# Loading and adding the expert results at the end of a hybrid MoE trunk: two queues, one engine

## The diff under test

SP loads the first expert's rows of the three tiles, and ScalarE's own queue loads the second expert's rows, two transfers a tile on each queue. GpSimd's additions and the semaphore `xf_pool` are gone. VectorE does the three operations over all 2048 columns.

```diff
--- before.py
+++ after.py
@@ -239,8 +239,8 @@
         h2_stored = [sem(f"h2_stored{j}") for j in range(3)]
         mod2_in, mod2T, wr_prod, wr_ready, x1Tp, x1T_out, lgp = map(sem, ("mod2_in", "mod2T", "wr_prod", "wr_ready", "x1Tp", "x1T_out", "lgp"))
 
-        gexp, gexp_in, mask_ready, rankp, tables, xf_ready, xf_pool = map(
-            sem, ("gexp", "gexp_in", "mask_ready", "rankp", "tables", "xf_ready", "xf_pool"))
+        gexp, gexp_in, mask_ready, rankp, tables, xf_ready = map(
+            sem, ("gexp", "gexp_in", "mask_ready", "rankp", "tables", "xf_ready"))
         Pm_ready, info, idx_ready, Xe_in, XTp, XeT_v, XeT_s = map(
             sem, ("Pm_ready", "info", "idx_ready", "Xe_in", "XTp", "XeT_v", "XeT_s"))
         sil_out, hid_ready, HTp, hidT_ready, Ye_v, Ye_s, iout_ready, scattered, routed = map(
@@ -265,15 +265,14 @@
             return 4 * (3 - c // 4) + c % 4
 
         ACT_TILES = (2, 5, 7, 10, 13, 15)
-        POOL_COLS = 768
-
-        def add_rows(eng, step, j, cols):
-
-            n = NT[j]
-            r0, r1, xj = yrow[0:n, 2 * j, cols], yrow[0:n, 2 * j + 1, cols], x1[0:n, j, cols]
-            step(eng.tensor_tensor(r0, r0, r1, ALU.add))
-            step(eng.tensor_tensor(r0, r0, g2b[0:n, STREAM[j], cols], ALU.mult))
-            return eng.tensor_tensor(xj, xj, r0, ALU.add)
+        ye_rows = ye_d.rearrange("(r h) (k n) -> r h k n", h=2, k=2)
+
+        def load_result(eng, j, c):
+
+            r = c * TOK + OFF[j]
+            for h in range(2):
+                eng.dma_start(yrow[0:NT[j], 2 * j + c, :].rearrange("q (k h n) -> q h k n", k=2, h=2)[:, h],
+                              ye_rows[r:r + NT[j], h]).then_inc(x_in[j], 16)
 
         def by_t(a, out=False):
 
@@ -387,13 +386,8 @@
 
 
             sp.wait_ge(routed, 1)
-            ye_rows = ye_d.rearrange("(r h) (k n) -> r h k n", h=2, k=2)
             for j in range(3):
-                for c in range(2):
-                    r = c * TOK + OFF[j]
-                    for h in range(2):
-                        sp.dma_start(yrow[0:NT[j], 2 * j + c, :].rearrange("q (k h n) -> q h k n", k=2, h=2)[:, h],
-                                     ye_rows[r:r + NT[j], h]).then_inc(x_in[j], 16)
+                load_result(sp, j, 0)
             for j in range(3):
                 n = NT[j]
                 dst = y_prompt[0, OFF[j]:OFF[j] + n, :] if j < 2 else y_sample[0]
@@ -555,10 +549,6 @@
                     pool.sem_inc(Ye_free, 1)
             pool.wait_ge(Xe_in, 16 * NE * passes + 32)
             pool.sem_inc(routed, 1)
-            pool.wait_ge(tail_in, 48)
-            for j in range(3):
-                pool.wait_ge(x_in[j], 80)
-                add_rows(pool, step, j, slice(0, POOL_COLS)).then_inc(xf_pool, 1)
             pool.wait_ge(cs_stored, 32)
 
 
@@ -787,10 +777,12 @@
                     for k in (1, 3):
                         act.activation(Ye[:, k * N:k * N + N], PB[2 + k][:, :], ACT.Copy).then_inc(Ye_s, 1)
 
+            act.wait_ge(routed, 1)
+            for j in range(3):
+                load_result(act, j, 1)
             for j in range(3):
                 n = NT[j]
                 act.wait_ge(xf_ready, j + 1)
-                act.wait_ge(xf_pool, j + 1)
                 act.activation(yrow[0:n, 2 * j + 1, :], x1[0:n, j, :], ACT.Square, accum_out=st[0:n, 80 + j:81 + j]).then_inc(fsq, 1)
                 act.wait_ge(fvar, j + 1)
                 act.activation(st[0:n, 86 + j:87 + j], st[0:n, 83 + j:84 + j], ACT.Sqrt).then_inc(fstd, 1)
@@ -1647,7 +1639,11 @@
             dve.wait_ge(tail_in, 48)
             for j in range(3):
                 dve.wait_ge(x_in[j], 80)
-                add_rows(V, step, j, slice(POOL_COLS, D)).then_inc(xf_ready, 1)
+                n = NT[j]
+                r0, r1, xj = yrow[0:n, 2 * j, :], yrow[0:n, 2 * j + 1, :], x1[0:n, j, :]
+                step(V.tensor_tensor(r0, r0, r1, ALU.add))
+                step(V.tensor_tensor(r0, r0, g2b[0:n, STREAM[j], :], ALU.mult))
+                V.tensor_tensor(xj, xj, r0, ALU.add).then_inc(xf_ready, 1)
                 if j:
                     finish(j - 1)
             finish(2)
```

## The computation

```
x = x + gate2 * hier_moe(h, ...)          # two expert results for each token, already weighted
y = x * rsqrt(mean(x * x) + EPS) * final_norm_g
```

## Baseline

| | us |
|---|---|
| median of the runs | 1430.35 |
| the profiled execution, its own time | 1430.36 |
| its span in the trace | 1428.3 |
| TensorE busy | 1198.2 (84%) |
| VectorE busy | 310.4 (22%) |
| ScalarE busy | 200.8 (14%) |
| GpSimd busy | 116.0 (8%) |

### One profiled run, no edit

The page is one execution under the profiler, slowest core; times in us unless marked ns, Lnnn a source line. Parts: engine busy times, 40 slices in busy tenths (PEclk is TensorE's granted clock), DMA queues, the critical chain, the costliest instruction groups (busy, mean ns, idle before and its releaser), DMA issues.

```text
span 1428.3 us, 16027 instructions
## 1 busy us (share of the span) xinstructions
PE 1198.2 (84%) x6320; PEld 643.5 (45%) x6321; DVE 310.4 (22%) x623; ACT 200.8 (14%) x385; POOL 116.0 (8%) x129
## 2 busy tenths in 40 slices
PE   2678999999999999999992299999988788778740
PEld 0225565565545445545542244444544444444420
DVE  0101222131122224120018500111111211111128
ACT  2001111012021222100012100010111111111102
POOL 2010000000000002000005100000000000000016
PEclk8778999989999999999995599999999999999975
DMA  9997787737557529642530468877999999999953
GB/s 333 421 350 279 282 336 291 278 143 294 232 197 281 230 73 357 225 189 77 226 118 33 177 247 305 308 276 296 378 413 412 414 412 402 393 412 412 425 204 105
DMA packets 71717, 401.09 MB, mean 281 GB/s; under 512 B 6489, under 2 KB 6713, under 8 KB 39645
## 3 DMA queue, kind: packets, MB, share of 16 engines
q1 hardware_dynamic: 63216, 368.59, 66.0%
q0 software_dynamic: 6944, 23.99, 5.1%
q10 hardware_dynamic: 1520, 7.98, 1.4%
HBM read 394.85 MB, written 17.22 MB: 288 GB/s over the span
## 4 chain that ended last, share of the span: by engine, by line
PE 65%; DMA 26%; DVE 6%; issue 1%; ACT 1%; SPq 0%; POOLq 0%; DVEq 0%
DMA arena<-in_w_up_dram 20%; PE bank L817 20%; PE bank L896 10%; PE bank L1163 8%; PE bank L823 5%; DMA arena<-in_w_ada_dram 5%; PE bank L810 5%; PE bank L1160 5%; PE bank L1186 4%; PE bank L914 1%; PE bank L1183 1%; DMA arena<-expert_rows 1%; PE bank L840 1%; DVE arena L1480 1%; DVE arena L1481 1%
## 5 line engine op out<-in xcount | busy, mean ns | idle before, releaser
L817 PE MATMUL bank<-arena 128*128 128x512 f32 x640 | 286.0, 597 | 0.0
L1160 PE MATMUL bank<-arena 128*64 128x256 f32 x1536 | 185.8, 399 | 59.9 <-DMA arena<-in_w_gate_dram 32.6
L817 PEld LDWEIGHTS bank<-arena 128*128 128x128 f32 x640 | 117.9, 190 | 135.5 <-issue 134.4
L1160 PEld LDWEIGHTS bank<-arena 128*64 128x64 f32 x1536 | 112.5, 143 | 138.0 <-DMA arena<-in_w_gate_dram 44.8
L896 PE MATMUL bank<-arena 128*128 128x320 f32 x512 | 143.2, 440 | 3.8 <-DVE arena L1258 3.8
L810 PE MATMUL bank<-arena 128*32 128x512 f32 x768 | 101.4, 669 | 44.5 <-DMA arena<-in_w_ada_dram 32.7
L896 PEld LDWEIGHTS bank<-arena 128*128 128x128 f32 x512 | 97.9, 192 | 51.1 <-issue 7.8
L1163 PE MATMUL bank<-arena 128*128 128x512 f32 x256 | 113.5, 604 | 7.5 <-issue 7.5
L1183 PE MATMUL bank<-arena 128*64 128x512 f32 x384 | 85.0, 595 | 6.0 <-DVE arena L1629 6.0
L1626 DVE SCALAR_TENSOR_TENSOR arena<-bank,arena 128x512 f32<-128x512 f32 x16 | 12.0, 751 | 348.5 <-PE bank L1160 232.4
L1163 PEld LDWEIGHTS bank<-arena 128*128 128x128 f32 x256 | 49.5, 194 | 70.2 <-issue 70.2
(11 more groups left out here) (314 smaller groups left out, 856.8 us busy)
## 6 DMA issues: line engine op xcount, KB each, us to landing
arena<-in_w_ada_dram SPq DMA_DIRECT2D x48, 2048.0 KB, 14.9
arena<-in_w_gate_dram SPq DMA_DIRECT2D x32, 2048.0 KB, 26.3
arena<-in_w_up_dram SPq DMA_DIRECT2D x32, 2048.0 KB, 27.1
arena<-in_w_down_dram SPq DMA_DIRECT2D x32, 2048.0 KB, 26.2
arena<-in_w_in_dram SPq DMA_DIRECT2D x20, 2048.0 KB, 7.8
arena<-in_w_out_dram SPq DMA_DIRECT2D x8, 2048.0 KB, 8.8
arena<-mod_final POOLq DMA_DIRECT2D x6, 1024.0 KB, 11.8
arena<-expert_rows SPq DMA_DIRECT2D x8, 512.0 KB, 8.6
```

The costliest lines, as they stand in the source:

```text
L817: last = mm(banks[j][:, :], lhsT=xT_[:, t, OFF[j]:OFF[j] + P], rhs=w, start=start, stop=stop)
L1160: last = mm(PB[bank][64 * h:64 * h + 64, 0:HALF], lhsT=XeT[:, t0 + t, 0:64], rhs=slots_w[slot][:, t, HALF * h:HALF * h + HALF], start=star ...
```

## On the chip

Faster: a run takes 0.57% less time than it did.

The changed kernel took 1422.29 us (median of 22 runs) beside 1431.3 us for the kernel before: ratio 0.9943, 95% interval [0.9928, 0.9958], 8.1 us less by the ratio (the ratio is of the means; the medians differ by 9.0). One run of the kernel before that took 4198.51 us is not in the ratio. In a later set of runs it took 1424.0 beside 1428.45 us: ratio 0.9969 [0.9955, 0.9983], 4.4 us less.

The account below looks back on a forecast made before the run. DMA engines bound the end until the second token tile lands, then VectorE; 13.2 + 8.6 = 21.8 us replaces 26.4, gaining 4.6, plus 0.5 for the landing: 1430.35 - 5.1, about 1425.2 us, range 1420 to 1430.

Parts of the forecast that it names:

- The engines take turns: VectorE's and GpSimd's shared additions at the end: a pair of slices costs the sum of both, 1.49 us alone, then 2.97.
- its rival, that 1280 columns cost 2.97 by themselves: VectorE's additions: 2048 columns then take 4.75 us, six additions 28.5, the end about 1440; no separate chance given.
- An addition of 2048 columns takes 2.2 us: VectorE alone after the second tile's landing: six additions and three finishes take 21.8 us in place of 26.4, gaining 4.6.
- The second tile's landing is the start of the sum: The end of the kernel: DMA engines bound it until the second token tile lands, at 1397.28 us; VectorE bounds it afterwards.
- The DMA engines are full at 286 GB/s, so a second queue brings only 0.5 us: Loads of the tiles: a second queue halves issue time, bytes come at much the same rate; the landing gains 0.5 us.

## Looking back

### Why the time fell, and what the prediction had right and wrong

The main cause is that VectorE no longer takes turns with GpSimd. The additions of 2048 columns had been shared, 1280 on VectorE and 768 on GpSimd, and each waited while the other's operation ran, so a pair took 3.01 us from start to start. VectorE alone does all 2048 columns every 2.33 us. From the first addition to the last scaling that is 29.26 us in place of 34.33: 5.1 us. This time depends on the additions alone: with the old additions and two load queues it was 34.34, with the new additions and one queue 29.25, and that kernel took 1422.93 us beside 1427.59 of the kernel before. With GpSimd set to work on tiles that nobody else uses, the changed kernel's VectorE operations went from 2.29 to 3.78 us and the whole to 1436.46 us, 1.0078 of the kernel before.

The prediction of 1425.2 us, 5.1 us less than before, was borne out in its size: 8.1 us less in one set of runs (1422.29 us), 4.4 in a later one (1424.0), both within its range of 1420 to 1430. Its steps were of unequal worth, and the sum owes something to luck: one term was 0.5 us too large, and 1.0 was missing.

- **The engines take turns.** The prediction read this from the first two operations before: 1.49 us, then 2.97 that ended 1.34 after GpSimd's. That was right, and its rival, that 1280 columns cost 2.97 by themselves, fell: 2048 cost 2.29. The Trainium skill, "SBUF — State Buffer", section "SBUF: two separate sides", describes a port pair that VectorE and GpSimd share under a lock held for a whole instruction, for VectorE operations with two inputs in SBUF among others; the trace agrees: beside GpSimd's work on other tiles VectorE's 2.29 us became 3.78, and each operation ended about its own length after the other engine's.
- **An addition of 2048 columns takes 2.2 us.** It took 2.29, so the six additions and the three normalizations after the second tile's start came to 22.3 us (1391.80 to 1414.11), not 21.8 as predicted, where the kernel before had 26.4: a gain of 4.1 there and not 4.6.
- **The second tile's landing is the start of the sum.** This step failed. The prediction took the chain's word that the loads bind up to that landing, 17.8 us after the first issue, and so counted no gain for the first tile's additions. They gave 1.0 us: the second tile's additions start 6.95 us after the first's, not 7.96. The landing was late by one part of the 64 in which the four loads of a tile report: 63 were there at 14.77 us, the last at 17.79, and in no other profile of this case did that tile take longer than 15.4. The wait in the chain was 0.45 us and cost nothing, since GpSimd, one operation behind, set when VectorE's next operation could end; with the loads on two queues and the additions still shared the wait was gone and the stretch from the first addition to the last scaling was as long as before (34.34 us, 34.33 before). With the 0.5 that the additions' size took away, the two make 5.1 where the prediction had 4.6.
- **The DMA engines are full at 286 GB/s, so a second queue brings only 0.5 us.** The size was near and the reason was not right. 286 was the mean of a stretch in which some 390 GB/s into tiles of 128 rows was followed by some 200 into the one of 64. One queue has a dip to 221 to 279 GB/s that two queues do not have. And the prediction gave the 0.5 to the second tile's landing, which nothing waits for after the change; what counts is the first tile's. Its additions start 8.3 to 8.4 us after the first issue with two queues in four profiles and 8.8 with one queue in the two with the new additions, so 0.4 to 0.6 us; the profile of the kernel before has 9.85. The Trainium skill, "DMA: Bandwidth & Descriptors", section "Issuing engines are not separate DMA queues", says that starting transfers from several engines saves only the time to initiate them; half a microsecond of 8.8 agrees with that in size (the first tile's last load is issued 1.5 us after the first load with one queue and 0.5 with two), though the dip shows that the rate moved as well; what makes the dip was not tested. With the queues alone changed the kernel took 1428.42 us beside 1427.59, ratio 0.9999 [0.9981, 1.0016], which is no gain that can be measured.

In the one profile of the kernel before the first tile came 1.0 us later than in the two profiles of one queue with the new additions. GpSimd and VectorE do nothing until that landing, so the additions can't be the reason. It was again one part of 64: 63 were there at 8.74 us after the first issue, the last at 9.75. Why that part was late, and whether it is so in other executions of that kernel, stays open. Nor is it shown why one set of runs gave 8.1 us and the other 4.4 (their intervals, 0.9928 to 0.9958 and 0.9955 to 0.9983, hardly meet); the end of the kernel gives 42.2 to 42.3 us after and 48.8 before, or 47.8 if that late microsecond is left out, so 5.5 to 6.6 of gain. The time ahead of the end moved by more than that between profiles of one and the same program (1376.55 and 1381.84 at the first load).

### What to carry to other kernels

Before an elementwise operation on two SBUF operands is split between VectorE and GpSimd, look whether their rows in the timeline are each as long as both together; if so, the split costs what GpSimd needs (1.4 to 1.8 us for 768 columns here) where VectorE needs 0.8 for the same columns (2.29 less 1.49). A wait that stands in the chain need not be worth its length: if another engine sets the pace behind it, the wait is absorbed. And a mean rate over a stretch is not the ceiling of the engines: look at it slice by slice before a second queue is priced.

### What the runs showed of the hardware

- The DMA engines moved about half as much into 64 rows: some 200 GB/s for the last tile (164 to 246 in slices of half a microsecond), against some 390 for tiles of 128 rows, with one queue and with two.
- One queue with all twelve transfers did not keep the engines at their rate: 221 to 279 GB/s between 4.5 and 6.5 us after the first issue, in which two queues moved 393 to 418. The dip is in all three profiles with one queue (lowest slices 221, 229 and 233) and in none of the four with two.
- One part of a load can land long after the rest: in the profile of the kernel before the last of 64 parts came 3.0 us after the others (14.77 and 17.79 us). VectorE's wait for a tile is for the last part.
- GpSimd's work delays VectorE also where it is on another tile, and the scaling with a column factor (two SBUF tensors) as well: 3.29 us beside GpSimd, 2.35 without it.
